# First MLP of a two-layer trunk: the next block's first up pair moves in front of a block's way down

**Profile.** One profiled execution on the slowest core, in us unless ns is written; L12 is line 12 of the kernel. 1 busy time (PEld: TensorE's weight loads), 2 busy tenths in 40 slices (PEclk: granted clock), 3 DMA queues, 4 the chain that ended last, 5 costly groups with the idle time before them and its releaser, 6 DMA issues.

```text
span 958.9 us, 15487 instructions; the slowest of 8 cores (957.5 to 958.9 us)
## 1 busy us (share of the span) xinstructions
PE 940.6 (98%) x6001; PEld 890.8 (93%) x6001; DVE 710.6 (74%) x1229; ACT 506.0 (53%) x919; POOL 15.9 (2%) x33
## 2 busy tenths in 40 slices
PE   9999999999999999999999999999999999999997
PEld 7899999999999899999999899989988899978886
DVE  5875676666789886896769766888853266689895
ACT  5612334344468632783357533774433455589985
POOL 0100000010000000000000000000000010000000
PEclk9999999999999999999999999999999999999999
DMA  8521111152122322222113211222264154199994
GB/s 261 178 67 44 53 59 63 49 160 83 67 65 69 102 75 67 89 89 89 67 66 105 94 67 62 86 94 89 66 208 139 61 172 172 51 323 312 334 331 160
DMA packets 32520, 114.77 MB, mean 120 GB/s; under 512 B 3920, under 2 KB 5072, under 8 KB 32320
## 3 DMA queue, kind: packets, MB, share of 16 engines
q1 hardware_dynamic: 29808, 103.30, 32.1%
q0 software_dynamic: 2496, 10.47, 3.5%
q10 hardware_dynamic: 144, 0.02, 0.0%
HBM read 113.25 MB, written 0.52 MB: 119 GB/s over the span
## 4 chain that ended last, share of the span: by engine, by line
PE 90%; DVE 4%; ACT 3%; issue 2%; DMA 1%; SPq 0%; DVEq 0%; ACTq 0%
PE PS L595 21%; PE PS L757 20%; PE PS L582 18%; PE PS L789 17%; PE PS L935 5%; PE PS L587 2%; DVE X L1976 1%; DVE W_lo L1862 1%; DVE raw L1851 1%; PE PS L1005 1%; PE PS L992 1%; DMA X<-x_in 1%; PE PS L637 1%; PE PS L977 1%; ACT W_hi L1129 1%
## 5 line engine op out<-in xcount | busy, mean ns | idle before, releaser
L789 PE MATMUL PS<-A_hi,W_hi 128*128 128x320 f32 x384 | 119.0, 310 | 3.1 <-DVE A_lo L1941 3.1
L789 PE MATMUL PS<-A_hi,W_lo 128*128 128x320 f32 x384 | 118.7, 309 | 0.0
L789 PE MATMUL PS<-A_lo,W_hi 128*128 128x320 f32 x384 | 118.4, 308 | 0.0
L1862 DVE TENSOR_TENSOR W_lo<-raw,W_hi 128x512 fp32r<-128x512 f32 (+1 forms) x160 | 85.1, 554 | 17.2 <-ACT W_hi L1129 10.3
L1976 DVE TENSOR_TENSOR X<-X,PS 128x320 f32<-128x320 f32 x128 | 60.5, 484 | 35.0 <-PE PS L789 33.8
L1146 ACT CAST W_hi<-raw 128x1024 fp32r<-128x1024 f32 x51 | 53.3, 1048 | 60.8 <-PE PS L582 29.8
L1584 DVE TENSOR_TENSOR W_lo<-raw,W_hi 128x1024 fp32r<-128x1024 f32 x51 | 62.2, 1220 | 27.5 <-ACT W_hi L1146 26.9
L757 PE MATMUL PS<-G_lo,W_hi 128*128 128x320 f32 x256 | 79.0, 309 | 0.0
L757 PE MATMUL PS<-G_hi,W_hi 128*128 128x320 f32 x256 | 79.0, 309 | 0.0
L757 PE MATMUL PS<-G_hi,W_lo 128*128 128x320 f32 x256 | 78.9, 308 | 0.0
L789 PEld LDWEIGHTS PS<-A_hi,W_hi 128*128 128x128 f32 x384 | 72.1, 188 | 4.0 <-DVE A_lo L1941 3.9
(11 more groups left out here) (334 smaller groups left out, 2476.4 us busy)
## 6 DMA issues: line engine op xcount, KB each, us to landing
raw<-weights SPq DMA_DIRECT2D x129, 512.0 KB, 3.3
X<-weights SPq DMA_DIRECT2D x24, 512.0 KB, 11.4
in_g<-weights SPq DMA_DIRECT2D x16, 512.0 KB, 11.1
spare<-weights SPq DMA_DIRECT2D x9, 512.0 KB, 11.2
M<-weights SPq DMA_DIRECT2D x9, 512.0 KB, 11.2
M<-bias_in POOLq DMA_DIRECT2D x13, 320.0 KB, 9.2
X<-x_in SPq DMA_DIRECT2D x8, 320.0 KB, 9.6
X<-x_in POOLq DMA_DIRECT2D x8, 320.0 KB, 8.6
```

The lines of the kernel that those rows point to most:

```text
L789: last = pe.matmul(down_ps(i, bank), down_w(fb, i, name, w)[:, P * m:P * (m + 1)], b, start=start and m == 0 and p == 0, stop=(m == len(ti ...
L1862: last = dve.tensor_tensor(lo, of(name), hi, ALU.subtract)
```

**Timings so far.**

- time, median of 3 runs: 961.04 us (960.61 to 989.7)
- span of the profiled execution, slowest core: 958.9 us (cores: 957.5 to 958.9)
- mean granted TensorE clock of the cores: 0.998 to 1.000
- PE busy: 940.6 us (98%)
- DVE busy: 710.6 us (74%)
- ACT busy: 506.0 us (53%)
- DMA, mean over the span: 120 GB/s
- chain that ended last: PE 90%, DVE 4%, ACT 3%, issue 2%, DMA 1%

**Computes.**

```python
def squared_relu_mlp(h, w1, w2):
    return jnp.square(jax.nn.relu(h @ w1)) @ w2

def reference(x, ...):
    for layer in range(2):
        h = rms_norm(x, mix_norm[layer])
        if layer % 2 == 0:
            x = x + retention_pool_mixer(h, ...)      # retention heads and multi-scale pooling
        else:
            x = x + chunk_attention(h, ...)
        x = x + squared_relu_mlp(rms_norm(x, ffn_norm[layer]), w_ffn_in[layer], w_ffn_out[layer])
    return rms_norm(x, final_norm)
```

**Patch.** The 16 up pairs get one numbering, q = 0 to 15, and the program is cut into stretches: pairs 0 to 4, way down of block 0, pairs 5 to 8, way down of block 1, pairs 9 to 12, way down of block 2, pairs 13 to 15, way down of block 3. So after block 0's pairs and before its way down comes the first pair of block 1, and so on. The splits of hidden tiles, the items of weights and the order of the weight loads follow the new order, and PSUM banks alternate through it. In the last block, the first pair of the way down does M7 ahead of S11. In the first pair of each way down, DVE reads S11 and M7 from PSUM ahead of the split of one item of weights. The number of products, matmuls, splits and loads is as it was.

```diff
+STRETCHES = [[q for q in range(PAIRS_FB * s + (s > 0), min(PAIRS_FB * (s + 1) + 1, PAIRS0))] for s in range(FB)]
...
+def product_order(pairs):
 
     order = []
-    for j in range(PAIRS_FB - 1):
-        order += [(j, "M1"), (j, "M5"), (j, "M2")] + [(j - 1, "M4")] * (j > 0) + [(j, "M6"), (j, "M3"), (j, "M7")]
-    j = PAIRS_FB - 1
-    return order + [(j, "M1"), (j, "M5"), (j - 1, "M4"), (j, "M6"), (j, "M2"), (j, "M7"), (j, "M3"), (j, "M4")]
-
-
-ORDER = product_order()
-AT = {jm: x for x, jm in enumerate(ORDER)}
+    for q in pairs[:-1]:
+        order += [(q, "M1"), (q, "M5"), (q, "M2")] + [(q - 1, "M4")] * (q > pairs[0]) + [(q, "M6"), (q, "M3"), (q, "M7")]
+    q = pairs[-1]
+    return order + [(q, "M1"), (q, "M5"), (q - 1, "M4"), (q, "M6"), (q, "M2"), (q, "M7"), (q, "M3"), (q, "M4")]
+
+
+ORDERS = [product_order(pairs) for pairs in STRETCHES]
...
+DOWN_FIRST = ("M1", "M5", "M2", "M6", "M3", "M7", "S11", "S12", "M4", "S22", "S21")
...
+LOADS = [*range(U_MLP0), *(u for s in range(FB) for units in (
+    [up_units(q) for q in STRETCHES[s]] + [down_units(s, i) for i in range(PAIRS_FB)]) for u in units),
+    *range(U_K1, N_UNITS)]
...
-                    up = PAIRS_FB * fb + PAIRS_FB - 1 + i
+                    up = STRETCHES[fb][-1] + i
...
-                    down(fb, i, "S11", 1, False, [hidden_left(k) for k in plain], plain_tile)
+                    if (fb, i) != (FB - 1, 0):
+                        down(fb, i, "S11", 1, False, [hidden_left(k) for k in plain], plain_tile)
                     pe.wait_ge(down_read, READS * pair + 3)
                     down(fb, i, "M7", 0, False, [hidden_sum(1, m) for m in first_pairs], sums(1))
+                    if (fb, i) == (FB - 1, 0):
+                        down(fb, i, "S11", 1, False, [hidden_left(k) for k in plain], plain_tile)
                     down(fb, i, "S12", 2, False, [hidden_right(k) for k in plain])
...
-                for j, name in ORDER:
-                    pair = PAIRS_FB * fb + j
+                for q, name in ORDERS[fb]:
+                    later = q >= STRETCHES[fb][0] + 2
                     if name == "M1":
-                        if fb and j < 2:
-                            pe.wait_ge(down_read, READS * (PAIRS_FB * fb - 1 + j))
-                        if fb == 0 and j == 1:
+                        if fb and not later:
+                            pe.wait_ge(down_read, READS * (PAIRS_FB * fb - 1 + q - STRETCHES[fb][0]))
+                        if q == 1:
                             pe.wait_ge(unit_read, C_MLP0)
-                        if j >= 2:
-                            pe.wait_ge(c21_made, pair - 1)
-                        product(fb, j, name, 0, True, lambda m: left(2 * m), first_ready)
+                        if later:
+                            pe.wait_ge(c21_made, q - 1)
...
                         if j >= 2:
                             act.wait_ge(t_made, 3 * PAIRS_FB + mixed + 2)
-                        act.copy(c2[j % 2][:, HW:WIN], up_ps(j, 2)).then_inc(r_kept, 1)
+                        elif q > first and j == 0:
+                            act.wait_ge(a_ready, KT * fb + KT - 2)
+                        act.copy(c2[j % 2][:, HW:WIN], up_ps(q, 2)).then_inc(r_kept, 1)
...
+                        if not final and i == 0 and n in (1, 3):
+                            square_tile(fb + 1, n // 2)
...
                     if i == 0:
                         first_sum(x)
-                        tile_lo(fb, KT - 2)
+                        if final:
+                            tile_lo(fb, KT - 2)
                     if final and i:
                         next_low(2 * i - 2)
                     down_add(fb, i, 2, a, 1, 0, ALU.subtract, "M6")
                     if i == 0:
+                        if final:
+                            tile_lo(fb, KT - 1)
                         split_item(x - 2)
-                        tile_lo(fb, KT - 1)
                         split_item(x - 1)
-                    if x < ITEMS * FB:
+                    if x < ITEMS:
                         split_item(x)
+                    if x < ITEMS and i:
                         split_item(x + 1)
                     down_add(fb, i, 3, a, 0, 1, ALU.add, "S11")
                     down_add(fb, i, 4, b, 1, 0, ALU.add, "M7")
+                    if i == 0:
+                        split_item(x + 1)
                     if final and i:
                         next_low(2 * i - 1)
-                    if x < ITEMS * FB:
+                    if x < ITEMS:
                         split_item(x + 2)
                     down_add(fb, i, 5, a, 1, 2, ALU.add, "S12")
```

More of the change, by code:

```diff
@@ L117, with down_item, down_step, down_of @@
 DOWN_STEP_ITEM = {"M1": 0, "M5": 0, "M2": 1, "M6": 1, "M3": 2, "M7": 2, "S11": 3, "S12": 3, "M4": 4, "S22": 5, "S21": 5}
-DOWN_LAST = tuple(DOWN.index(name) for name in ("M5", "M6", "M7", "S12", "M4", "S21"))
+DOWN_FIRST = ("M1", "M5", "M2", "M6", "M3", "M7", "S11", "S12", "M4", "S22", "S21")
+DOWN_LAST = ("M5", "M6", "M7", "S12", "M4", "S21")
 DOWN_AHEAD = {1: 0, 3: 1, 6: 2, 7: 3, 8: 4, 10: 5}
 READS = 8
[L121 to L132, removed]
-def last_step(x):
[L137 to L141, removed]
+ITEMS_AT = [sum(len(ORDERS[t]) + PAIRS_FB * len(DOWN_ITEMS) for t in range(s)) for s in range(FB + 1)]
+STEPS_AT = [sum(len(ORDERS[t]) + PAIRS_FB * len(DOWN) for t in range(s)) for s in range(FB + 1)]
+ITEMS = ITEMS_AT[FB]
+UP_ITEM = {qm: ITEMS_AT[s] + n for s in range(FB) for n, qm in enumerate(ORDERS[s])}
+UP_STEP = {qm: STEPS_AT[s] + n for s in range(FB) for n, qm in enumerate(ORDERS[s])}
+ITEM_UP = {x: qm for qm, x in UP_ITEM.items()}
+def down_item(s, i, n):
+    return ITEMS_AT[s] + len(ORDERS[s]) + len(DOWN_ITEMS) * i + n
+def down_step(s, i, name):
+    order = DOWN_FIRST if (s, i) == (FB - 1, 0) else DOWN
+    return STEPS_AT[s] + len(ORDERS[s]) + len(DOWN) * i + order.index(name)
+def down_of(x):
+    s = max(t for t in range(FB) if ITEMS_AT[t] <= x)
+    return s, *divmod(x - down_item(s, 0, 0), len(DOWN_ITEMS))
+def last_step(x):
+    if x in ITEM_UP:
+        return UP_STEP[ITEM_UP[x]]
+    s, i, c = down_of(x)
+    return down_step(s, i, DOWN_LAST[c])
+def up_seq(q):
+    return q + PAIRS_FB * ((q - 1) // PAIRS_FB if q else 0)
+def down_seq(s, i):
+    return STRETCHES[s][-1] + 1 + PAIRS_FB * s + i
 T_ID = 0
@@ L177, in whole, with up_units, down_units @@
     return sum(not in_mlp0(u) for u in range(n))
+def up_units(q):
+    u = U_MLP0 + 2 * KT * (q // PAIRS_FB) + 2 * (q % PAIRS_FB)
+    return u, u + 1
+def down_units(s, i):
+    u = U_MLP0 + 2 * KT * s + KT + 2 * i
+    return u, u + 1
+LOADS = [*range(U_MLP0), *(u for s in range(FB) for units in (
+    [up_units(q) for q in STRETCHES[s]] + [down_units(s, i) for i in range(PAIRS_FB)]) for u in units),
+    *range(U_K1, N_UNITS)]
 def places(first, more, skip=False):
-    free, made, taken, items = [(i, None, N_UNITS) for i in range(first)], first, [], []
-    for u in range(N_UNITS):
+    free, made, taken, items = [(i, None, N_UNITS) for i in range(first)], first, {}, []
+    for u in LOADS:
         if skip and in_mlp0(u):
@@ L187, in places @@
                 slots = [(-1, 2 * place + half, before) for place, before, _ in free for half in (0, 1)]
-                for x in range(ITEMS * FB):
+                for x in range(ITEMS):
                     _, slot, before = slots.pop(0)
@@ L199, in places @@
         place, before, times = free.pop(0)
-        taken.append((place, before))
+        taken[u] = place, before
         if times > 1:
@@ L402, in down_raw, with down_bank, down_ps, up_bank @@
             return raw_quarter(u, name in ("M2", "M3", "M4"))[:, 0:MIXED]
[L404 to L416, removed]
+        def down_bank(s, i, of):
+            return ((4, 5, 6, 0), (7, 2, 3, 1))[(i + STRETCHES[s][-1] + 1) % 2][of]
+        def down_ps(s, i, of):
+            return PS[:, down_bank(s, i, of), 0:HW]
+        def up_bank(q, of):
+            return ((4, 5, 6), (7, 2, 3))[q % 2][of]
+        def up_ps(q, of):
+            return PS[:, up_bank(q, of), 0:HW]
         def w_part(u, lo):
@@ L533, in _ @@
                     unit(k // 2)
-            for u in range(KT // 2, N_UNITS):
+            for u in LOADS[KT // 2:]:
                 unit(u)
@@ L746, in _, with product @@
             t1, t2 = slice(HALO, HALO + HW), slice(HALO + HW, HWIN)
-            def product(fb, j, name, bank, start, of, ready=None):
-                x = ITEMS * fb + AT[j, name]
+            def product(q, name, bank, start, of, ready=None):
+                x = UP_ITEM[q, name]
                 pe.wait_ge(up_ready, x + 1)
                 for m in range(PAIRS_FB):
-                    if ready is not None and fb == 0 and j == 0:
+                    if ready is not None and q == 0:
                         pe.wait_ge(ready, m + 1)
@@ L756, in product @@
                     for i, (w, b) in enumerate(((0, hi), (0, lo), (1, hi))):
```

(147 more changed lines are left out.)

109 lines of the change are left out of this document (49 added, 60 removed).

**Estimate beforehand.** TensorE was taken to bound the first MLP, with pauses only at the start of each way down. Gains of 8.1 + 1.5 us less 1.2 us of new waits gave 8.4 us: 952.6 us, within 951 to 957 us.

**Effect.** New time over old: 0.9929, so faster.

The changed kernel takes 953.63 us (median of 5 runs, 953.34 to 954.97) against 960.61 us: a ratio of 0.9929, 95% interval 0.9916 to 0.9941, so by the ratio 6.8 us or 0.7% faster. In this and the later comparisons some executions of a kernel were disturbed and much longer (989.7 us among those of before); they stand in the medians, and the ratios leave them out.

The account below looks back on a forecast made before the run.

Parts of the forecast that it names:

- Three blocks with both pauses gone, 8.1 us: Start of the way down, blocks 0 to 2: moved up pair and earlier read remove both TensorE pauses, 3 x 2.7 us.
- Block 3, 1.5 us: Last block's way down: the pause for DVE's read goes, the hidden tile's shrinks behind M7's six matmuls; 1.5 us gained.
- New short waits, 1.2 us: First MLP: ACT and DVE must carry late hidden tiles among weights in the new order; 1.2 us allowed as loss.
- The way to slower: Three turns: copies wait for buffers, weights come late, TensorE loses about 4 us each instead of 2.7; about 965 us.

**Why the prediction was right, and where it missed.**

The prediction was 952.6 us with a range of 951 to 957 us; the change took the kernel from 960.61 to 953.63 us (ratio 0.9929, interval 0.9916 to 0.9941).

**What bounds the kernel.** The prediction said that TensorE is busy at its full clock all through the first MLP but for two pauses at the start of each block's way down, about 10 us in all: one for the low part of the block's last hidden tiles, one before M4 for DVE's reads of S11 and M7. No more than these can be won. This holds: they were 10.9 us, counted by how late the matmuls behind a pause start. The MLP's stretch went from 428.24 to 420.90 us with the same matmuls, and its 7.34 us are the whole gain of the kernel. The stages behind only start earlier, as it said. It put all pauses there; one more, of 0.42 us by starts, stands late in block 3's way down in both kernels.

**The main cause of the gain.** TensorE waited at each turn for operations of DVE that stood behind work not needed yet, and most of these waits are gone: all pauses of the stretch together fell from 11.3 to 4.0 us by starts. Two things do this, and they overlap. With nothing but DVE's reads of two products put ahead of one item of weights the stretch was 5.22 us shorter; with nothing but the pairs moved, 4.75 us. No pair has to be moved for it: with DVE's reads first, the last tile's low part earlier and M7 ahead of S11 in every block, the stretch was 6.75 us shorter and the kernel took 0.9925 of the time before, against 0.9929 with the change. Moving the pairs in place of M7 in blocks 0 to 2 is worth the last 0.6 us of the stretch.

**Three blocks with both pauses gone, 8.1 us.** The term measured 7.1 us, and the step missed for block 0. The prediction took its pause of 1.21 us to be of the kind that the moved pair covers. It is a wait of M6 for DVE's read of M1, and that read stands behind four operations on DVE that scale the first two tiles of `X`, 1.6 us. The change keeps them behind the last pair's M3, now pair 4, so they moved along, and 1.07 of 1.47 us stayed. With the four operations put into a stretch where DVE waits, the pause was gone. The other five pauses went as predicted.

**Block 3, 1.5 us.** The size came out (2.65 to 0.77 us, less a new pause of 0.27 us: 1.6 us), but by luck, as the shares were the other way round: the tile's pause, which was only to shrink, is gone, and the read's, which was to go, kept 0.77 of 1.35 us. With M7 ahead of S11, PE has six matmuls less between the end of S11 and M4, and M4 needs the reads of both.

**New short waits, 1.2 us.** They measured 1.44 us: 0.48 us in each of the three later ways up. TensorE's M7 waits there for ACT's copy of M6, and ACT waits ahead of that copy for a difference that DVE computes behind operations on weights. The copy put ahead removed all three. The prediction allowed for such waits without a place for them. In sum, 7.1 + 1.6 - 1.4 gives the 7.3 us measured, for the 8.4 us forecast.

**The way to slower**, copies and weights so late that 4 us are lost at each turn, did not come about: no wait for an item of weights shows at the turns, and with the scaling of `X` and the copy of M6 moved nothing but block 3's pauses was left.

In the Trainium skill, "DVE: scalar operands, raw-bit mode, write accounting and state across instructions", section 5, says that DVE's queue is one in-order queue. The traces agree: in block 1, DVE's reads of finished products began 1.92 us after a sum of weights, behind a wait for ACT and three operations on other weights, and 0.34 us after the same sum when they stood first in the program.

**What to carry to other kernels.**

When an engine at its peak has short pauses at a turn, look at the in-order program of the engine that it waits for: what stands right ahead of the operation it needs, and who needs that? Put reads that free a PSUM bank ahead of work for later; try that before moving whole products between stages. Treat each pause as its own, also where it stands in the same place of every round: here one of four had another cause, and a piece tied to "the last pair" moved along with it.

**What the runs showed of the hardware.**

A pause of 2.06 us idle on TensorE, in the changed kernel with the reads put back behind the weights, was followed by a stretch at a granted clock of 0.50, so of the two levels the lower, 1.2 GHz for 2.4: 13 matmuls 0.267 us apart, 1.6 us lost. The clock fell so on seven of the eight cores, each with a pause of 2.06 to 2.09 us idle, and 0.7 to 1.7 us behind it. On core 6 the pause was as long (2.07 us idle) and the clock stayed at 1.00; its span was 952.8 us against 956.5 us of the slowest. The kernel before has eight pauses of 1.03 to 1.21 us idle in its MLP, and the granted clock of that stretch is 1.00 on all eight cores. "Trainium Architecture — The Big Picture", section "What this means for kernel authors", in the Trainium skill says that PE runs at 1.2 or 2.4 GHz depending on recent activity. The traces of this stretch agree, with 0.50 and 1.00; the split of the cores shows that the same pause may or may not cost the clock.
